# A decoder trunk on eight cores: stick-breaking sums as two rounded passes, and a finer start after three LayerNorms

**Profiler page.** The page is one execution under the profiler, slowest core; times in us unless marked ns, Lnnn a source line. Parts: engine busy times, 40 slices in busy tenths (PEclk is TensorE's granted clock), DMA queues, the critical chain, the costliest instruction groups (busy, mean ns, idle before and its releaser), DMA issues.

```text
span 833.3 us, 11428 instructions; the slowest of 8 cores (821.4 to 833.3 us)
## 1 busy us (share of the span) xinstructions
PE 815.8 (98%) x4858; PEld 620.8 (74%) x4858; DVE 556.2 (67%) x631; ACT 384.6 (46%) x419; POOL 20.0 (2%) x30
## 2 busy tenths in 40 slices
PE   7999999999999999999999999999999999999997
PEld 7999999999988888878768865555565555655453
DVE  4988888888744344696665448888898888641112
ACT  5555445445442233154543456777657775500000
POOL 0100000000000000101200000000000000000000
PEclk9999999999999999999999999999999999998887
DMA  8623333333387342239538997999999999999990
GB/s 265 184 83 125 118 104 102 102 101 101 116 249 225 107 138 58 70 98 281 173 87 252 305 287 213 333 348 345 341 335 337 348 337 334 343 343 342 325 329 18
DMA packets 26754, 181.28 MB, mean 218 GB/s; under 512 B 3144, under 2 KB 3272, under 8 KB 6608
## 3 DMA queue, kind: packets, MB, share of 16 engines
q1 hardware_dynamic: 26224, 178.92, 66.1%
q0 software_dynamic: 480, 1.64, 0.8%
HBM read 180.29 MB, written 0.26 MB: 217 GB/s over the span
## 4 chain that ended last, share of the span: by engine, by line
PE 88%; DVE 6%; ACT 2%; DMA 2%; issue 1%; POOL 0%; SPq 0%; DVEq 0%; ACTq 0%
PE ps L598 24%; PE ps L599 24%; PE ps L600 24%; PE ps L609 10%; DVE w_lo L1693 2%; DMA raw<-stream 2%; PE ps L1045 1%; PE ps L937 1%; PE ps L1113 1%; DVE stats L1729 1%; DVE xn L1726 1%; POOL rms L2292 0%; DVE xn L1741 0%; PE ps L960 0%; PE ps L1185 0%
## 5 line engine op out<-in xcount | busy, mean ns | idle before, releaser
L1693 DVE TENSOR_TENSOR w_lo<-raw_more,w_hi 128x2048 fp32r<-128x2048 f32 x41 | 93.8, 2291 | 11.2 <-ACT w_hi L1317 11.2
L598 PE MATMUL ps<-T_hi,left_hi 128*128 128x256 f32 x320 | 89.6, 280 | 1.0 <-issue 0.5
L1693 DVE TENSOR_TENSOR w_lo<-raw,w_hi 128x2048 fp32r<-128x2048 f32 (+2 forms) x35 | 76.0, 2171 | 20.7 <-ACT w_hi L1317 20.7
L599 PE MATMUL ps<-T_lo,left_hi 128*128 128x256 f32 x320 | 89.3, 279 | 0.0
L598 PE MATMUL ps<-B_hi,left_hi 128*128 128x256 f32 x304 | 85.0, 280 | 2.1 <-ACT B_full L1368 1.1
L599 PE MATMUL ps<-B_lo,left_hi 128*128 128x256 f32 x304 | 84.9, 279 | 0.0
L1317 ACT ACTIVATE w_hi<-raw_more 128x2048 fp32r<-128x2048 f32 x41 | 78.3, 1910 | 10.8 <-PE ps L600 10.8
L598 PE MATMUL ps<-w_hi,xo_hi 128*66 128x512 f32 x208 | 82.8, 398 | 0.0
L599 PE MATMUL ps<-w_lo,xo_hi 128*66 128x512 f32 x208 | 82.1, 395 | 0.0
L600 PE MATMUL ps<-w_hi,xo_lo 128*66 128x512 f32 x208 | 81.7, 393 | 0.0
L1317 ACT ACTIVATE w_hi<-raw 128x2048 fp32r<-128x2048 f32 (+2 forms) x35 | 63.5, 1816 | 35.4 <-PE ps L600 26.2
(11 more groups left out here) (276 smaller groups left out, 1652.9 us busy)
## 6 DMA issues: line engine op xcount, KB each, us to landing
raw_more<-stream SPq DMA_DIRECT2D x59, 1024.0 KB, 13.1
raw<-stream SPq DMA_DIRECT2D x57, 1024.0 KB, 7.2
raw_block<-stream SPq DMA_DIRECT2D x35, 1024.0 KB, 13.2
raw_freed<-stream SPq DMA_DIRECT2D x6, 1024.0 KB, 22.9
raw<-stream SPq DMA_DIRECT2D x6, 768.0 KB, 5.1
xn<-x_tokens SPq DMA_DIRECT2D x8, 512.0 KB, 6.6
raw<-stream SPq DMA_DIRECT2D x2, 512.0 KB, 10.4
gb<-ln_first POOLq DMA_DIRECT2D x2, 512.0 KB, 8.9
```

Of the source, the lines that this page charges most:

```text
L598: pe.matmul(dst, left[0], right[0], start=first, stop=False, **more)
L599: pe.matmul(dst, left[0], right[1], start=False, stop=False, **more)
L1693: dve.tensor_tensor(lo[:, cut], raw[RAW_SLOT[u]][:, cut], hi[:, cut], ALU.subtract).then_inc(lo_done(u)[0], 1)
```

**Timings so far.**

| | before |
|---|---|
| time, median of 3 runs | 834.97 us (834.53 to 835.84) |
| the profiled execution, its own time | 835.13 us |
| its span, slowest core (core 2) | 833.3 us |
| spans of the cores | 821.4 to 833.3 us |
| PE busy | 815.8 us (98%) |
| DVE busy | 556.2 us (67%) |
| ACT busy | 384.6 us (46%) |
| chain that ended last | PE 88%, DVE 6%, ACT 2%, DMA 2%, issue 1% |
| weight stream, second half of the span | 325 to 348 GB/s in nearly every slice of 1/40 |

**Computes.**

```python
def swiglu(x, w_gate, w_up, w_down):
    return (jax.nn.silu(x @ w_gate) * (x @ w_up)) @ w_down

# stick-breaking, for one block of queries
z = jnp.einsum('bqhd,bkhd->bhqk', qb, k, preferred_element_type=jnp.float32) * scale
past = key_pos[None, :] < q_pos[:, None]
log_beta = jax.nn.log_sigmoid(z)
log_not = jnp.where(past, log_beta - z, 0.0)
later = lax.cumsum(log_not, axis=3, reverse=True) - log_not
w = jnp.where(past, jnp.exp(log_beta + later), 0.0)

# each layer
x = layer_norm(DEEPNORM_ALPHA * x + 0.5 * f1, ln_g[layer, 0], ln_b[layer, 0])
x = layer_norm(DEEPNORM_ALPHA * x + m, ln_g[layer, 1], ln_b[layer, 1])
x = layer_norm(DEEPNORM_ALPHA * x + 0.5 * f2, ln_g[layer, 2], ln_b[layer, 2])
```

**Change tried.** In the stick-breaking part, the mask is added to the scores by a matmul with the identity ahead of them, so a masked score is -1e30 when softplus is taken, and the multiplication by the mask and the later addition of it go. The running sums are two passes of fp32r matmuls over rounded high words (made by ScalarE) and low words (made by VectorE), with matrices that ScalarE has rounded and negated during the first FFN. ScalarE takes the exponential straight from PSUM. Some word splits of coming weight units change places with this work on ScalarE and VectorE.

After LayerNorms 1, 2 and 3, the first 256 columns of x are finished, turned and split by themselves, and the product that follows starts on them; four clock-keeping matmuls between the two halves go, and the last four transposes stand inside the product. VectorE makes the low words of the first two units in parts. In the own-row FFNs, the last chunk's h rows are transposed inside the down product of the chunk ahead of it, no longer after it. The matrix C_KEEP is no longer filled, and two waits of the weight stream (units U_FFN2 + 13 and + 15) are now on the running sums.

```diff
+        stick_hi = [place("stick_hi_rest", [P, TT - 1, GW], F32R, spare_at + 8 * KB + 4160),
+                    place("stick_hi_last", [P, 1, GW], F32R, spare_at + 8 * KB)]
+        stick_lo = [place(f"stick_lo{g}", [P, TT, GW], F32R, at_g) for g, at_g in enumerate((tail_at, left_at + 4224))]
+        sum_rules = place("sum_rules", [P, 5 * P], F32R, cst_at + 4 * C_MIXER)
...
-                n = ROWS[k]
                 place_gains(k)
                 keep_clock(2)
-                for kt in range(KT):
-                    if kt == 4:
-                        keep_clock(4)
-                    if kt % 4 == 0:
-                        pe.wait_ge(x_done, TT + 2 * (k - 1) + kt // 4 + 1)
-                    mm = pe.transpose(ps[:, TURN_BANK + kt // 4, (kt % 4) * n:(kt % 4 + 1) * n],
-                                      xn[0:n, 0, kt * P:(kt + 1) * P], ident[0:n, 0:n])
-                    if kt % 4 == 3:
-                        mm.then_inc(turned, 1)
+                pe.wait_ge(x_quarter, k)
+                for kt in range(2):
+                    mm = pe.transpose(ps[:, Y_BANKS[k][0], kt * R:(kt + 1) * R], xn[0:R, 0, kt * P:(kt + 1) * P],
+                                      ident[0:R, 0:R])
+                mm.then_inc(turned_quarter, 1)
+                pe.wait_ge(x_done, TT + 2 * (k - 1) + 1)
+                for kt in range(2, 4):
+                    mm = pe.transpose(ps[:, TURN_BANK, (kt - 2) * R:(kt - 1) * R], xn[0:R, 0, kt * P:(kt + 1) * P],
+                                      ident[0:R, 0:R])
+                mm.then_inc(turned, 1)
+
+            def turn_second(k):
+
+                pe.wait_ge(x_done, TT + 2 * (k - 1) + 2)
+                for kt in range(4, 8):
+                    mm = pe.transpose(ps[:, TURN_BANK + 1, (kt - 4) * R:(kt - 3) * R], xn[0:R, 0, kt * P:(kt + 1) * P],
+                                      ident[0:R, 0:R])
+                mm.then_inc(turned, 1)
+
+            def open_units(k, u0, bank):
+
+                dst = ps[0:R, bank, :]
+                if k == 1:
+                    wait_unit(u0)
+                else:
+                    pe.wait_ge(w_lo_most, k - 1)
+                hi, lo = words(u0, 4)
+                pe.wait_ge(x_hi_quarter, k)
+                for kt in range(2):
+                    pe.matmul(dst, xo_hi[:, kt, :], hi[:, kt, :], start=kt == 0, stop=False)
+                    pe.matmul(dst, xo_hi[:, kt, :], lo[:, kt, :], start=False, stop=False)
+                pe.wait_ge(x_lo_quarter, k)
+                for kt in range(2):
+                    pe.matmul(dst, xo_lo[:, kt, :], hi[:, kt, :], start=False, stop=False)
+                turn_second(k)
+                own_ready(k + 1, 0)
+                for kt in range(2, 4):
+                    if k > 1 and kt == 3:
+                        wait_unit(u0)
+                    mm = own_product(bank, UNIT // 4, xo_left(kt), (hi[:, kt, :], lo[:, kt, :]), False, False)
+                mm.then_inc(unit_done, 1)
+                own_ready(k + 1, 1)
+                hi, lo = words(u0 + 1, 4)
+                pe.wait_ge(w_lo_half, k)
+                for kt in range(4, 8):
+                    if kt == 6:
+                        wait_unit(u0 + 1)
+                    mm = own_product(bank, UNIT // 4, xo_left(kt), (hi[:, kt - 4, :], lo[:, kt - 4, :]), False, kt == KT - 1)
+                mm.then_inc(unit_done, 1)
...
             def scores(g):
+                if g == 0:
+                    pe.wait_ge(rules_ready, 3)
                 for i in range(TT):
+                    pe.matmul(ps[:, 4 * g + i, 0:GW], ident_r[:], penalty_r[:, i, :].unsqueeze(1).broadcast_to([P, GROUP, R]),
+                              start=True, stop=False, skip_group_check=True)
                     for j in range(PAIR):
                         m = PAIR * g + j
                         mm = pe.matmul(ps[:, 4 * g + i, j * PW:(j + 1) * PW], kT_sb[:, m, i * P:(i + 1) * P],
-                                       qT_sb[:, m, :], start=j == 0, stop=False, skip_group_check=True)
+                                       qT_sb[:, m, :], start=False, stop=False, skip_group_check=True)
                 mm.then_inc(z_done, 1)
 
             def cumulate(g):
 
-                pe.wait_ge(stick_ready, g + 1)
+                def rules(i):
+                    if i == 0:
+                        return [(0, C_TRI_OWN)] + [(j, C_REST_COLS) for j in range(1, TT)]
+                    return [(0, C_OWN_ROWS), (i, C_TRI)] + [(j, C_ONES) for j in range(i + 1, TT)]
+
+                def rule(c):
+                    return sum_rules[:, c - C_MIXER:c - C_MIXER + P]
+
+                pe.wait_ge(stick_hi_done, 2 * (g + 1))
                 for i in range(TT):
-                    if i == 0:
-                        parts = [(0, C_TRI_OWN)] + [(j, C_REST_COLS) for j in range(1, TT)]
-                    else:
-                        parts = [(0, C_OWN_ROWS), (i, C_TRI)] + [(j, C_ONES) for j in range(i + 1, TT)]
-                    for n, (j, c) in enumerate(parts):
-                        mm = pe.matmul(ps[:, 4 * g + i, 0:GW], cst[:, c:c + P], sticks[g][:, j, :], start=False,
-                                       stop=n == len(parts) - 1, skip_group_check=True)
+                    for j, c in rules(i):
+                        high = stick_hi[1][:, 0, :] if j == TT - 1 else stick_hi[0][:, j, :]
+                        pe.matmul(ps[:, 4 * g + i, 0:GW], rule(c), high, start=False, stop=False, skip_group_check=True)
+                pe.wait_ge(stick_lo_done, g + 1)
+                for i in range(TT):
+                    for n, (j, c) in enumerate(rules(i)):
+                        mm = pe.matmul(ps[:, 4 * g + i, 0:GW], rule(c), stick_lo[g][:, j, :], start=False,
+                                       stop=n == len(rules(i)) - 1, skip_group_check=True)
                 mm.then_inc(cum_done, 1)
...
-            pe.wait_ge(logw_ready, 1)
+            pe.wait_ge(sbw_ready, 1)
...
+                            if i == CHUNKS - 2 and half == f == 1:
+                                turn_hidden(CHUNKS - 1)
...
-                for i in range(CHUNKS + 1):
+                open_units(k - 1, a[0], 0)
+                for i in range(1, CHUNKS + 1):
                     if i < CHUNKS:
                         if i >= 2:
 
                             pe.wait_ge(ho_done, CHUNKS * nth + i - 1)
-                        if i == 0:
-                            own_ready(k, 0)
                         gate_up(a[i], i, 0)
-                    if i >= 1:
                         turn_hidden(i - 1)
-                    if i < CHUNKS:
-                        if i == 0:
-                            own_ready(k, 1)
                         gate_up(b[i], i, 4)
-                    if i >= 1:
-                        down(i - 1)
+                    down(i - 1)
...
+                        if i == CHUNKS - 2 and f == 1:
+                            turn_hidden(CHUNKS - 1)
...
-                    wide_units(U_CONV + 6 * j + 2 * n, n, xo_left, None,
-                               (lambda half: own_ready(4, half)) if j == n == 0 else None)
+                    if j == n == 0:
+                        open_units(3, U_CONV, 0)
+                    else:
+                        wide_units(U_CONV + 6 * j + 2 * n, n, xo_left)
...
             def turn_own_hi(k):
...
+                act.wait_ge(turned_quarter, k)
+                act.activation(xo_hi[:, 0:2, :], ps[:, Y_BANKS[k][0], 0:2 * R].rearrange("p (k n) -> p k n", k=2),
+                               ACT.Copy).then_inc(x_hi_quarter, 1)
...
...
+            act.activation(sum_rules[:], cst[:, C_MIXER:C_MIXER + 5 * P], ACT.Copy, scale=-1.0).then_inc(rules_ready, 1)
+            act.activation(penalty_r[:], cst[:, C_PEN:C_PEN + TT * R].rearrange("p (t q) -> p t q", t=TT),
+                           ACT.Copy).then_inc(rules_ready, 1)
+            act.wait_ge(ident_in, 16)
+            act.activation(ident_r[:], ident, ACT.Copy).then_inc(rules_ready, 1)
...
+            def stick_high(g):
+                act.wait_ge(stick_ready, g + 1)
+                if g == 1:
+
+                    act.wait_ge(cum_done, 1)
+                act.activation(stick_hi[1][:], sticks[g][:, TT - 1:TT, :], ACT.Copy).then_inc(stick_hi_done, 1)
+                act.activation(stick_hi[0][:], sticks[g][:, 0:TT - 1, :], ACT.Copy).then_inc(stick_hi_done, 1)
+
             def weights(g):
-                act.wait_ge(logw_ready, g + 1)
-                act.activation(sbw[g][:], sbw[g][:], ACT.Exp).then_inc(sbw_ready, 1)
+                act.wait_ge(cum_done, g + 1)
+                act.activation(sbw[g][:], ps[:, 4 * g:4 * g + 4, 0:GW], ACT.Exp).then_inc(sbw_ready, 1)
...
             values_copy(2)
             softplus(0)
+            stick_high(0)
             split_hi(U_OUT + 1)
-            split_hi(U_OUT + 2)
             weights(0)
             softplus(1)
+            stick_high(1)
+            split_hi(U_OUT + 2)
             split_hi(U_OUT + 3)
```

(114 more changed lines are left out.)

**Estimate beforehand.** TensorE was taken to bound the kernel where the change acts, busy but for short waits. Gains of 3.0 + 1.8 + 1.2 + 0.4 = 6.4 us gave 828.6 us, with a range of 826.5 to 831.3 us.

**Effect.** The edit saved 0.63% of the run time.

The changed kernel took 830.22 us (median of 4 runs, 829.97 to 830.47), where the kernel before took 835.40 us beside it (4 runs, 834.53 to 836.23). The ratio is 0.9937, with a 95% interval of 0.9926 to 0.9949: 5.2 us, or 0.6%, faster. The forecast was 828.6 us, in a range of 826.5 to 831.3 us.

The account below looks back on a forecast made before the run.

Parts of the forecast that it names:

- The price of an fp32r matmul: Stick-breaking sums: 264 columns take 0.12 us, 26 matmuls 3.1 us, saving 2.9 us per group, less 0.5 us for mask matmuls.
- The order of the splits holds the third output unit: Stick-breaking: VectorE splits U_FFN2 first, mixed heads' low words ready at 492.8; third output unit can't start before; 3.0 us, not 4.8.
- I count 3.0 us: Stick-breaking: gain left of 4.8 us once the third output unit waits for the mixed heads' low words.
- The finer start: LayerNorms 1 to 3: last scaling to first product about 1.2 us, from 2.27; transposes return 0.45; 0.6 us each, 1.8 us.
- The earlier turn: LayerNorms 2 and 3: 0.79 us wait goes, VectorE's low words take back part, 0.6 us each; last FFN 0.4 us.
- The weight stream could keep part: Weight stream, at some 340 GB/s to near the end, could keep part of the gain; no size given.
- The way to the other side: Own-row stage heads: low words in parts and moved splits stall TensorE at three stages, 837 us; slower by over 0.2%: chance 0.02.
- the first term: Stick-breaking part of the forecast sum: 3.0 us gained.
- the others together: Remaining forecast gains: 1.8 us after the LayerNorms, 1.2 us at LayerNorms 2 and 3, 0.4 us in the last FFN.

**Why the prediction was right in its direction and size, and where it missed.**

The change made the kernel 5.2 us faster, 0.6%, and the forecast was 6.4 us. It has two causes of about equal weight. The first is that the running sums of stick-breaking attention went from 13 plain fp32 matmuls per group of heads to two passes of 13 fp32r matmuls: with that arithmetic alone put back, the stage up to LayerNorm 1 took 4.1 us longer and the kernel 834.4 us, within a microsecond of the kernel before. With the whole stick-breaking part put back that stage took its old 272.5 us, 3.4 us more than on the cores of the changed kernel whose clock held and 1.8 us more than on the others, and the kernel took 832.3 us. The second cause is what was done at the LayerNorms and with the last chunk: 1.15 us from each LayerNorm to the next, 0.35 us behind the third and 0.45 us in the last FFN, 3.1 us on the slowest core. It alone took the kernel from 835.1 to 832.3 us.

- **The price of an fp32r matmul.** I put 264 columns at 0.12 us from the spacing of 512-column ones, 3.1 us for 26. The two passes took 3.41 us, for 6.05 us of the single one. Right in kind, and 0.3 us too cheap per group. The Trainium skill, in "FP8 and Floating Point Precision", section "TensorE Precision Notes", says that true fp32 makes four passes through the array. This case's trace comes near that: a plain product took 6.05 / 13 = 0.47 us and an fp32r one of the same shape 1.73 / 13 = 0.13 us, 3.5 times less.
- **The order of the splits holds the third output unit.** I expected the low words of the mixed heads at 492.8 us, behind the split of the first unit of the next FFN, and 3.0 us of gain where TensorE alone would give 4.8. TensorE did wait 2.2 us there, and where the clock held the stage gained 3.4 us, so TensorE alone would have given some 5.6 us. The mechanism is right and both sizes were too small. With the split moved behind the mixed heads the wait was gone and the stage took 1.7 us less than where the clock had held.
- **What I left out: the clock.** The step that failed is "I count 3.0 us": it priced the wait for the mixed heads as a delay and nothing more. On cores 0 to 4 TensorE's granted clock was 0.50, its level of 1.2 GHz, for about 3.3 us behind the 2.19 us of idle time, and the stage gained only 1.8 us there, not 3.4. With nine idle matmuls put into the wait the clock stayed at 1.00 and the stage took 269.1 us on all eight cores instead of 270.7 us on five. The Trainium skill, in "TensorE: Matmul & The Clock Gate", Part 1, has the same two levels, the low one after idling; this trace agrees with 0.50 and 1.00. My sum held the third output unit back by that wait, and I should have asked what a wait of that length does to the clock, as TensorE's longest wait in that stretch had been 0.92 us before the change.
- **The finer start, 0.6 us at each LayerNorm.** From one LayerNorm to the next the kernel gained 1.15 us; with the early turn taken out 0.6 us of it remained. Behind LayerNorm 3 it was 0.35 us. Right in two and too high in the third. From VectorE's last scaling to the first product passed 1.33 us, for 1.2 expected, and the four transposes inside the product cost 0.22 us, half of the 0.45 I had put. The gain isn't that of the clock-keeping matmuls: leaving these out of the kernel before changed nothing (ratio 1.0004), since the first product waited for VectorE's low words anyway.
- **The earlier turn, 0.6 us net at LayerNorms 2 and 3 and 0.4 us at the end.** Turning late again cost 0.5 us at each and 0.4 to 0.5 us in the last stretch. Right within 0.1 us, with the take-back by VectorE that the sum had.
- **The weight stream could keep part.** Not on the slowest core, which had no wait for it. It did on the cores with the full clock in the last FFN: core 0 waited 3.0 us for weights there, core 1 4.8 us, where core 5 of before had waited 0.7 us. Before the change the stream ran at 325 to 348 GB/s from 521 us on, and not in the whole second half of the span.
- **The way to the other side, 837 us, if the low words in parts ran VectorE behind TensorE.** It didn't come. On the slowest core TensorE has no wait above 0.2 us between 500 us and the last FFN, and one of 0.5 us where that begins, which the kernel before has too.

The sum by stages is 3.4 + 1.15 + 1.15 + 0.35 + 0.45 = 6.5 us on core 7 and 1.6 us less on the cores whose clock fell. That the forecast's 6.4 us is so near the first of these is in part luck: the first term was 0.4 us too small (3.4 for 3.0) and the others together 0.3 us too large (3.1 for 3.4). The kernel's time gained 5.2 us. In the profile part of the difference is on core 4 the fall of the clock (598.4 us from the first down rounding to the end, for 603.5 before) and on core 7 a start of the down products 2 us later than on core 2 of before. Over its span core 4 has a mean granted clock of 0.979 and cores 5 to 7, where it didn't fall at the wait, 0.981 and 0.982. In the other three executions the slowest core has 0.980, 0.982 and 0.980, which suggests that in two of the four it was a core whose clock had fallen. How much of the missing 1.2 us stems from the one and how much from the other stays open: only one execution of each kernel has a trace, and filling the wait, which kept the clock at 1.00, left the kernel at 829.9 and 830.3 us; in the one of these with a trace the slowest core was one that had started late.

**What to carry to other kernels.**

Where sums by 0/1 matrices run in plain fp32, an exact split into two rounded words was 1.8 times as fast on TensorE at 264 columns (3.41 for 6.05 us). Here its rounding fitted into a place where another operation of the chain was dropped. Look at what VectorE and ScalarE do just ahead of the words that TensorE waits for: an early split of a unit that nobody needs yet cost a wait of 2.2 us, and another 1.6 us of clock on five of eight cores; such a wait is to be filled or, better, ordered away. Judge a gain of a few microseconds stage by stage over all cores, since the spread of the cores' starts, here over 3 us, is as large as what is looked for.

**What the hardware showed that I had not expected.**

- An idle time of 2.19 us drops the clock on some cores and not on others in the same execution: 5 of 8 here. Which ones differs from one traced execution to the next: with the last turn put back it held on core 0 only, with plain sums on cores 0, 1, 3 and 4, in the changed kernel on cores 5, 6 and 7.
- In the last FFN one or more pairs of cores get a granted clock of 0.81 while the others keep 1.00, and these pairs set the kernel's time. In the profile before, core 2 (first window) and core 5 (second):

```profile
770.00:790.00 20.00, 20.00 (x128) 0.81 1.00 327
```

```profile
770.00:790.00 20.00, 20.00 (x151) 1.00 1.00 347
```

  The two executions without such a pair were 829.63 us (plain sums) and 826.23 us (late turn), about 5 us under the others of their kernels.
- The cores with the full clock are now near the stream's end. From the first products of the last FFN to the end they took 70.3 us before (core 5) and 72.6 us after (core 0), the difference being waits for weights. With the split moved, core 4, one with the full clock, had 8.5 us of them and ended at 823.2 us, only 1.7 us under the slowest core. So a further gain ahead of the last FFN would soon be taken back by the stream on these cores; no run here shows it on the slowest ones.
- Some cores run the first FFN's gate and up products 1% slower at a granted clock of 1.00: 1350 matmuls between 41 and 200 us for some 1364 on the others. Cores 5, 6 and 7 of the changed kernel and core 6 of the one before did. No run here says why.
